# The four latent blocks of a hybrid layer run first and back to back; constants, cache loads and attention steps come later

## What was changed

- c0, c1, c2 and c3 are loaded and computed first, one after the other. c0 begins on the first of the four pieces of x, and its low-weight pass comes before its low-x pass.
- The query product qa follows; its transposition, the product `misc` and the query's sum of squares move behind x0. Slot 0 has no row chunks, and the chunks and steps of the attention move one slot later; z, gate and mla chunks are spread over the slots behind in other portions (the number of chunks is the same).
- The constants are issued by SyncE after c3 rather than by ScalarE at the start; the weights of `misc` and the angles after qa. SyncE no longer waits for the first piece of x.
- ScalarE and VectorE do the rows' work for query, step sizes, key rotation and decays within slots 0 and 1.
- GpSimd loads the transposed cache in slot 5 and the other copy of it in slot 9, with a semaphore of its own, rather than both as soon as the latents are normalised (slot 1 to 2).

```diff
 SLOTS = SB
-SLOT_CHUNKS = [[("rope", k) for k in range(4)], [("n0", k) for k in range(4)], [("n1", k) for k in range(4)],
-               [("C", k) for k in range(4)], [("C", k) for k in range(4, 8)]]
+
+
+def _rows(name, first, last):
+    return [(name, k) for k in range(first, last)]
+
+
+SLOT_CHUNKS = [[], _rows("rope", 0, 4), _rows("n0", 0, 4), _rows("n1", 0, 4), _rows("C", 0, 4), _rows("C", 4, 8)]
 for _i in range(4):
-    SLOT_CHUNKS.append([("uk%d" % (2 * _i), 0), ("uk%d" % (2 * _i + 1), 0), ("z0", _i)])
-SLOT_CHUNKS += [[("z0", k) for k in range(4, 8)], [("z1", k) for k in range(4)], [("z1", k) for k in range(4, 8)]]
-for _n in ("gs", "gm"):
-    SLOT_CHUNKS += [[(_n, k) for k in range(4)], [(_n, k) for k in range(4, 8)]]
-SLOT_CHUNKS += [[("uv0", k) for k in range(4)], [("uv1", k) for k in range(4)]]
-for _a, _b in ((0, 3), (3, 6), (6, 9), (9, 11), (11, 13), (13, 16)):
-    SLOT_CHUNKS.append([("mla", k) for k in range(_a, _b)])
+    SLOT_CHUNKS.append([("uk%d" % (2 * _i), 0), ("uk%d" % (2 * _i + 1), 0)] + _rows("z0", 2 * _i, 2 * _i + 2))
+SLOT_CHUNKS += [_rows("z1", 0, 4), _rows("z1", 4, 8), _rows("gs", 0, 4), _rows("gs", 4, 7), _rows("gs", 7, 8) + _rows("gm", 0, 3),
+                _rows("gm", 3, 5), _rows("gm", 5, 8), _rows("uv0", 0, 4), _rows("uv1", 0, 4)]
+for _a, _b in ((0, 3), (3, 7), (7, 10), (10, 13), (13, 16)):
+    SLOT_CHUNKS.append(_rows("mla", _a, _b))
 assert len(SLOT_CHUNKS) == SLOTS
 
-ORDER = [("c0", 0), ("c1", 0)] + [("qa", k) for k in range(4)] + [("c2", 0), ("c3", 0)]
+ORDER = [("c%d" % j, 0) for j in range(RB)] + [("qa", k) for k in range(4)]
 for _b in range(SLOTS):
     ORDER += [("x%d" % _b, 0)] + SLOT_CHUNKS[_b]
 ORDER += [("ssm", k) for k in range(16)] + [("out", k) for k in range(8)]
...
-SLOT_STEPS = {2: ["rope_tr"], 3: ["n0_tr", "ck0_tr"], 4: ["n1_tr", "ck1_tr"], 5: ["C_tr"], 6: ["uk_tr0", "uk_tr1"],
-              7: ["uk_tr2", "uk_tr3"], 8: ["uk_tr4", "uk_tr5"], 9: ["uk_tr6", "uk_tr7"], 10: ["cks_tr", "scores"],
-              11: ["B0_tr"], 12: ["pt0"], 13: ["pt1"], 14: ["pts", "olat"], 15: ["os_tr"], 17: ["uv0_tr"], 18: ["uv1_tr", "aown"],
-              19: ["E"], 20: ["sE"], 23: ["cb"]}
+SLOT_STEPS = {1: ["csum"], 2: ["tok"], 3: ["rope_tr"], 4: ["n0_tr", "ck0_tr"], 5: ["n1_tr", "ck1_tr"], 6: ["C_tr"],
+              7: ["uk_tr0", "uk_tr1"], 8: ["uk_tr2", "uk_tr3"], 9: ["uk_tr4", "uk_tr5"], 10: ["uk_tr6", "uk_tr7"],
+              11: ["cks_tr", "scores"], 12: ["B0_tr"], 13: ["pt0"], 14: ["pt1"], 15: ["pts", "olat"], 16: ["os_tr"],
+              18: ["uv0_tr"], 19: ["uv1_tr", "aown"], 20: ["E"], 21: ["sE"], 23: ["cb"]}
 X_LAG = 2
 
...
                 if s == 1:
                     for i in range(X_PIECES // 2, X_PIECES):
                         sp.dma_start(x0[:, x_piece(i), :], xT[:, x_piece(i), :]).then_inc(x_in[i], 16)
-                    sp.wait_ge(x_in[0], 16)
                 buffer = BUFFER_OF[s]
                 if LOADS_OF[s] > 1:
 
@@ -426,9 +430,13 @@
                 sp.dma_start(chunk(s), (wcore, wall)[src][i]).then_inc(raw_loaded[buffer], 16)
                 if s == 2:
                     sp.dma_start(xown[:], xo).then_inc(own_in, 16)
-                if s == 4:
+                if s == 3:
+                    sp.dma_start(con[:], consts).then_inc(const_in, 16)
                     sp.dma_start(vec[:], vecs).then_inc(const_in, 16)
                     sp.dma_start(cstate[:], stateC).then_inc(const_in, 16)
+                if s == 7:
+                    sp.dma_start(wmisc[:], misc).then_inc(misc_in, 16)
+                    sp.dma_start(cs[:], cossin).then_inc(misc_in, 16)
...
+                if n == 0:
+
+                    for k in range(KB):
+                        if k % (KB // X_PIECES) == 0:
+                            pe.wait_ge(x_hi, k // (KB // X_PIECES) + 1)
+                        pe.matmul(out, whi[:, h, column[k]], xh[:, k, :], start=k == 0, stop=False)
+                    pe.wait_ge(split_lo, 1)
+                    for k in range(KB):
+                        pe.matmul(out, wlo[:, slot, column[k]], xh[:, k, :], start=False, stop=False)
+                    for k in range(KB):
+                        if k % (KB // X_PIECES) == 0:
+                            pe.wait_ge(x_lo, k // (KB // X_PIECES) + 1)
+                        mm = pe.matmul(out, whi[:, h, column[k]], xl[:, k, :], start=False, stop=k == KB - 1)
+                    mm.then_inc(chunk_used, 1)
+                    return
                 for k in range(KB):
                     pe.matmul(out, whi[:, h, column[k]], xh[:, k, :], start=k == 0, stop=False)
-                pe.wait_ge(x_lo, X_PIECES)
                 for k in range(KB):
                     pe.matmul(out, whi[:, h, column[k]], xl[:, k, :], start=False, stop=False)
...
-                pe.wait_ge(kv_in, 48)
+                pe.wait_ge(kv_in, 32)
...
+                pe.wait_ge(ckk_in, 16)
...
-            pe.wait_ge(x_hi, X_PIECES)
-            split_block("c0")
-            split_block("c1")
-            pe.wait_ge(misc_in, 32)
-            for i in range(X_PIECES):
-                pe.wait_ge(x_in[i], 16)
-            out = opened("M", "misc")
-            for k in range(KB):
-                mm = pe.matmul(out[0:96, 0:T], wmisc[:, k, :], x0[:, k, :], start=k == 0, stop=k == KB - 1)
-            mm.then_inc(bank_done["M"], 1)
+            for j in range(RB):
+                split_block(f"c{j}")
             pe.wait_ge(own_in, 16)
             out = opened("T", "qa")
             for k in range(4):
@@ -707,27 +722,32 @@
                     mm = pe.matmul(out[W * e:W * e + W, :], xown[:, 2 * k + e, :],
                                    chunk(SEQ_OF["qa", k])[:, N * e:N * e + N], start=k == 0, stop=k == 3)
                 mm.then_inc(chunk_used, 1)
-            split_block("c2")
-            pe.wait_ge(const_in, 48)
-            wait_freed(pe, "T", "qa")
-            turn_rows("qa", qa_tm)
-            split_block("c3")
-            out = opened("M", "qsum")
-            pe.wait_ge(q_sq, 1)
-            for j in range(RB):
-                mm = pe.matmul(out[:, 0:W], ones, qsq[:, j, :], start=j == 0, stop=j == RB - 1)
-            mm.then_inc(bank_done["M"], 1)
             for b in range(SLOTS):
                 split_block(f"x{b}")
                 if b == 0:
+                    pe.wait_ge(const_in, 48)
+                    wait_freed(pe, "T", "qa")
+                    turn_rows("qa", qa_tm)
+                    pe.wait_ge(misc_in, 32)
+                    out = opened("M", "misc")
+                    for k in range(KB):
+                        mm = pe.matmul(out[0:96, 0:T], wmisc[:, k, :], x0[:, k, :], start=k == 0, stop=k == KB - 1)
+                    mm.then_inc(bank_done["M"], 1)
+                    out = opened("M", "qsum")
+                    pe.wait_ge(q_sq, 1)
+                    for j in range(RB):
+                        mm = pe.matmul(out[:, 0:W], ones, qsq[:, j, :], start=j == 0, stop=j == RB - 1)
+                    mm.then_inc(bank_done["M"], 1)
+                if b == 1:
                     pe.wait_ge(q_ready, 1)
-                if b == 1:
-                    latent_sum()
-                    steps_by_frame()
                 if b - X_LAG >= GROUPS:
                     turn_x(b - X_LAG)
                 for step in SLOT_STEPS.get(b, ()):
-                    if step in ("ck0_tr", "ck1_tr", "cks_tr"):
+                    if step == "csum":
+                        latent_sum()
+                    elif step == "tok":
+                        steps_by_frame()
+                    elif step in ("ck0_tr", "ck1_tr", "cks_tr"):
...
-            act.dma_start(wmisc[:], misc).then_inc(misc_in, 16)
-            act.dma_start(cs[:], cossin).then_inc(misc_in, 16)
-            act.dma_start(con[:], consts).then_inc(const_in, 16)
             hi(0)
             for i in range(X_PIECES):
                 f = x_piece(i)
                 act.wait_ge(x_in[i], 16)
                 act.copy(xh[:, f, :], x0[:, f, :]).then_inc(x_hi, 1)
             hi(1)
-            hi(2)
 
             def latent(j):
                 wait_bank(act, "A", f"c{j}")
@@ -897,34 +913,34 @@
                 act.activation(csq[:, j, :], src, ACT.Square)
                 act.copy(ckr[:, j, :], src).then_inc(free_of("A", f"c{j}"), 1)
 
-            latent(0)
-
-            act.wait_ge(dt_pre, 1)
-            act.activation(small[:, 0:1], vec[0:HEADS_SSM, V_ALOG:V_ALOG + 1], ACT.Exp)
-            link(act.activation(dt_a, dt_a, ACT.Exp))
-            act.activation(dt_a, dt_a, ACT.Ln, bias=1.0).then_inc(dt_ln, 1)
-            latent(1)
+            for j in range(RB):
+                latent(j)
+                hi(j + 2)
             evac("T", "qa", qa_tm[:])
-            hi(3)
-
-            evac("R", "qa", qa2[:].rearrange("p j e t -> p (j e t)"))
-            latent(2)
-            act.wait_ge(q_sum, 1)
-            act.activation(qsq[:], qaT[:], ACT.Square).then_inc(q_sq, 1)
-            hi(4)
```

(270 more changed lines are left out.)

## The program it belongs to

```python
proj = x @ lp['w_in']
gate_pre, z, xbc, dt_raw, q_a, kv_a = jnp.split(proj, IN_SPLITS, axis=-1)
xbc, conv_new = _causal_conv(xbc, conv_state, lp['conv_w'], lp['conv_b'])
dt = jax.nn.softplus(dt_raw + lp['dt_bias'])
...                                     # SSD scan over chunks, y_ssm = yg @ w_ssm_proj
q = (_rmsnorm(q_a) * lp['q_norm_g']) @ lp['w_q_b']
ckv, kpe = jnp.split(kv_a, [KV_RANK], axis=-1)
ckv = _rmsnorm(ckv) * lp['kv_norm_g']
kpe = _rope(kpe[:, :, None, :], pos)[:, :, 0, :]
...                                     # scores in the latent space, softmax, o_lat, w_uv
mix = (g_ssm * y_ssm + g_mla * y_mla) @ lp['w_out']
h = _layernorm(ALPHA * x + mix, lp['ln1_g'], lp['ln1_b'])
ff = jnp.square(jax.nn.relu(h @ lp['w_up'])) @ lp['w_down']
y = _layernorm(ALPHA * h + ff, lp['ln2_g'], lp['ln2_b'])
```

## Baseline

| | |
|---|---|
| time, median of 3 runs | 402.43 us (402.41 to 402.89) |
| span of the profiled execution, slowest core | 402.3 us (cores 391.3 to 402.3) |
| TensorE busy (PE) | 361.2 us, 90% |
| VectorE, ScalarE, GpSimd busy | 155.8, 115.7, 28.3 us |
| moved by DMA | 114.82 MB, mean 285 GB/s |
| chain that ended last | PE 73%, DMA 18%, ACT 3%, DVE 3% |
| TensorE's wait for the cast of x (first instruction) | 11.1 us |
| granted clock in 33.9 to 38.8 us, in 39.5 to 42.8 us | 0.65, 1.00 |
| 300 to 330 us: PE busy, DMA share, rate | 25.19 us, 1.01, 342 GB/s |

### Its profile

One profiled execution on the slowest core, in us unless ns is written; L12 is line 12 of the kernel. 1 busy time (PEld: TensorE's weight loads), 2 busy tenths in 40 slices (PEclk: granted clock), 3 DMA queues, 4 the chain that ended last, 5 costly groups with the idle time before them and its releaser, 6 DMA issues.

```text
span 402.3 us, 5410 instructions; the slowest of 8 cores (391.3 to 402.3 us)
## 1 busy us (share of the span) xinstructions
PE 361.2 (90%) x2154; PEld 204.2 (51%) x2154; DVE 155.8 (39%) x293; ACT 115.7 (29%) x240; POOL 28.3 (7%) x72
## 2 busy tenths in 40 slices
PE   0896999889999999999999999999997799987663
PEld 0866665567667456645697667456333233321110
DVE  3236774059644435331546798623010111101002
ACT  4127566053532046322434283003001000000001
POOL 0021013010211031000000110000000000000000
PEclk9998999989999999999999999655898599999998
DMA  8999899999999099954999999993699999999990
GB/s 232 316 318 358 237 299 342 290 336 345 330 333 293 5 270 297 310 170 124 315 322 323 331 330 290 305 326 117 209 310 344 341 347 304 324 343 342 348 303 37
DMA packets 31978, 114.82 MB, mean 285 GB/s; under 512 B 3760, under 2 KB 3904, under 8 KB 31696
## 3 DMA queue, kind: packets, MB, share of 16 engines
q1 hardware_dynamic: 30240, 108.24, 82.8%
q0 software_dynamic: 896, 4.00, 3.1%
q10 hardware_dynamic: 816, 2.23, 1.8%
HBM read 113.17 MB, written 1.29 MB: 284 GB/s over the span
## 4 chain that ended last, share of the span: by engine, by line
PE 73%; DMA 18%; ACT 3%; DVE 3%; SPq 1%; issue 1%
PE ps_T L471 26%; DMA wraw<-in_wall 8%; PE ps_A L457 8%; PE ps_A L460 6%; PE ps_A L463 6%; DMA wlate<-in_wall 4%; DMA wraw<-in_wcore 4%; PE ps_A L471 3%; PE ps_R L479 3%; PE ps_M L557 2%; PE ps_M L542 2%; PE ps_T L635 2%; DMA x<-in_xT 1%; PE ps_M L653 1%; PE ps_R L495 1%; PE ps_M L655 1%
## 5 line engine op out<-in xcount | busy, mean ns | idle before, releaser
L1094 DVE TENSOR_TENSOR wlo<-wraw,whi 128x1024 fp32r<-128x1024 f32 x28 | 34.2, 1222 | 68.6 <-ACT whi L875 68.6
L457 PE MATMUL ps_A<-xh,whi 128*128 128x288 f32 x224 | 39.4, 321 | 14.0 <-ACT xh L890 11.1
L1159 DVE SCALAR_TENSOR_TENSOR cv<-xp,vec,cv 128x292 f32<-128x292 f32 x72 | 37.6, 522 | 30.4 <-ACT cv L944 28.6
L457 PEld LDWEIGHTS ps_A<-xh,whi 128*128 128x128 f32 x224 | 32.6, 200 | 32.6 <-issue 20.4
L875 ACT CAST whi<-wraw 128x1024 fp32r<-128x1024 f32 x28 | 29.3, 1046 | 55.4 <-DMA wraw<-in_wcore 40.9
L471 PE MATMUL ps_T<-wraw,xown 128*64 128x512 f32 x160 | 37.2, 598 | 0.6 <-DMA wraw<-in_wcore 0.6
L460 PE MATMUL ps_A<-xl,whi 128*128 128x288 f32 x224 | 36.2, 307 | 0.0
L463 PE MATMUL ps_A<-xh,wlo 128*128 128x288 f32 x224 | 34.6, 297 | 0.0
L460 PEld LDWEIGHTS ps_A<-xl,whi 128*128 128x128 f32 x224 | 33.3, 200 | 0.0
L463 PEld LDWEIGHTS ps_A<-xh,wlo 128*128 128x128 f32 x224 | 31.8, 191 | 0.0
L1460 DVE TENSOR_SCALAR ff_tm<-ps_T 128x512 f32<-128x512 f32 x4 | 2.8, 692 | 51.6 <-PE ps_T L471 51.6
(11 more groups left out here) (292 smaller groups left out, 444.4 us busy)
## 6 DMA issues: line engine op xcount, KB each, us to landing
wraw<-in_wall SPq DMA_DIRECT2D x106, 512.0 KB, 9.7
wraw<-in_wcore SPq DMA_DIRECT2D x58, 512.0 KB, 9.0
wlate<-in_wall SPq DMA_DIRECT2D x34, 512.0 KB, 14.5
wlate<-in_wcore SPq DMA_DIRECT2D x6, 512.0 KB, 9.2
cacheT_s<-in_cacheT POOLq DMA_DIRECT2D x1, 1024.0 KB, 13.9
ckKc<-in_cacheK POOLq DMA_DIRECT2D x1, 1024.0 KB, 18.4
s_in<-in_stateS POOLq DMA_DIRECT2D x1, 1024.0 KB, 8.2
x<-in_xT ACTq DMA_DIRECT2D x2, 288.0 KB, 6.5
```

The costliest lines, as they stand in the source:

```text
L457: pe.matmul(out, whi[:, h, column[k]], xh[:, k, :], start=k == 0, stop=False)
L1094: tt(wlo[:, slot, :], wraw[:, slot, :], whi[:, n % HI_RING, :].bitcast(F32), ALU.subtract).then_inc(split_lo, 1)
L1159: stt(cv[:, u, :], xp[:, u, 1 + tap:1 + tap + CW], v1(V_CONVW + tap * SB + b), cv[:, u, :], ALU.mult, ALU.add).then_inc(tap_chain if tap < ...
```

## Expected

TensorE was taken to set the time around the change, transfers the end. Saving 7.2 us at the start, less about 1.8 us of wait, nets 5.4; less 0.4 for a new wait, 397.4 us, range 394.8 to 400.8.

## Measured

The kernel now needs 2.2% more time.

The changed kernel takes 412.59 us (median of 4 runs) against 402.66 us of the kernel before beside it: 1.0219 times the time before, 95% interval 1.0178 to 1.026. It is slower. The profiled execution has a span of 410.4 us on its slowest core (cores 401.9 to 410.4). TensorE's work is the same, 362.4 us busy against 361.2; 88% of the span and not 90%.

A forecast was written before the change was run, and what follows sets the result against it.

The forecast's parts named there:

- the later slots keep their work and the steps moved one slot later stay behind TensorE: Slots after the start: work unchanged, steps one slot later never hold TensorE up; no cost was put on them.
- The gain at the start: Start of the slots: 7.2 us saved, about 1.8 us back as a wait, net 5.4 us.
- The earlier start: First matmuls: c0 starts on the first piece of x, not at 11.08 us after all four; about 3 us gained.
- The wait for x0's weights: At x0, now ninth weight chunk: weights land near 28.2 us, TensorE is ready near 27.4; about 1.8 us lost.
- the old pause of 2.7 us and 1.5 us of slow matmuls: TensorE's stand at 30.3 us for the query rows and the slow matmuls after it: both should go.
- A new small wait: An allowance, with no place named, for a new wait: 0.4 us taken off the gain.
- The prediction's strongest way to a loss: Weights hold TensorE in the first slots, later decays and steps delay state-space outputs: 403.5 us; slower given chance 0.07.
- moving the cache loads relieves the weights: Later slots: loading the cache copies at other times eases the weight loads; no size given.
- a change at the start passes through to the end: From the start to the kernel's end: transfers start when TensorE frees buffers, so the gain passes nearly whole.

## Looking back

### Why the prediction was wrong

The prediction was a gain of 5 us, 397.4 us; the kernel took 412.59 us, 2.2% longer than before.

**The main cause of the measured outcome** is one wait of 8.7 us (5.5 to 9.6 us over the cores) in slot 10, where there was none. The change moves the attention steps one slot later. With that, slot 10 has TensorE turn x8, uk6 and uk7 through two PSUM banks, so uk7 needs the bank that VectorE empties of x8; and the score products, 16 us of TensorE without a weight chunk that used to follow right behind x10, come a slot later. VectorE's copy of x8 stands in its program behind the low part of x11, two blocks ahead, and that stands behind x11's weights. These landed at 127.1 us, some 5 us later than before the change; TensorE stood from 123.0 to 131.7 us, though the four row chunks that come before x11 needed none of it. The proof is by order alone: with only x11's cast and low part moved behind that copy, loads and work unchanged, the kernel took 1.0082 times the time before (1.0048 to 1.0116), not 1.0219, and the wait was 2.4 us. With x8 also turned behind the slot's row chunks and the end decays (the decay factors up to the last frame) made earlier it took 0.9958 times (0.9929 to 0.9987). The Trainium skill, "PSUM — Partial Sum Buffer", section "Engine vs sequencer instructions", says that the queues of ScalarE, VectorE and GpSimd are strictly first in, first out; the trace agrees: VectorE does nothing from 122.0 to 128.2 us, and its copy out of a bank that was full at 122.3 us stands behind the waiting instruction.

**The step that failed is that the later slots keep their work and the steps moved one slot later stay behind TensorE.** The amount of work was in fact the same (TensorE busy 362.4 against 361.2 us), but the steps did not stay behind it: the prediction put nothing on them, and did not look at which engine's queue a bank's release stands in, nor what it stands behind. They cost 8.7 us. The kernel before had the same late cast and the same low part in its slot 9 and paid nothing: its x11 cast began at 121.8 us, before x10's last matmul ended, slot 10 turned two blocks through the two banks and not three, and TensorE went on into the scores.

**The gain at the start was mis-sized, about 5.4 us forecast and 0.9 us measured** (median of the cores at the start of x1, at equal work). With the later waits taken out the changed kernel took 0.9958 times the time before, 1.7 us less of 405 and not 5.
- The earlier start held: 7.35 us for the first matmul where it was 11.08 (medians of the cores 8.6 and 12.0). But it waited 1.18 us for the second piece of x, and the next two passes took 2.12 us each where 1.23 is usual, so that c1 began at 15.0 us and not 17.4 (medians): 2.4 of the 3.4 us were left.
- The wait for x0's weights was seen but put at 1.8 us with no loss behind it; it was 2.46 us. They landed at 30.7 us, not 28.2. By then the DMA had moved 286 GB/s x 30.7 us = 8.8 MB, where 7.1 MB moved by 25 us in the kernel before and two chunks make 8.2 MB. The loads issued up to and with x0's weights are 7.8 MB by their sizes, so 1.0 MB of later loads had gone first; in the kernel before, when c2's landed, it was 0.4 MB. The Trainium skill, "DMA: Bandwidth & Descriptors", section "Queues, rings and completion order", has it that completion is not in order even within one issuing engine's DMAs. The trace agrees as far as these sums go; no run here isolates it.
- That the old pause of 2.7 us and 1.5 us of slow matmuls would go did not come true: they moved. TensorE stood 2.46 us for x0, and the second pass behind took 2.12 us, as after the old pause. These 4.2 us were moreover read from the slowest core alone: over the eight cores of the kernel before the old pause was 0.2 to 2.7 us, median 1.3, and passes of about 2 us stand behind it on only two of them, while the pause at x0 was 0.7 to 3.6 us, median 2.4, with such passes on two as well. In the kernel before the granted clock of 33.9 to 38.8 us, behind the old pause, is 0.65 on average, that is part of the time at the lower of its two levels.

**A new small wait was put at 0.4 us; in slot 2 one took 2.45 us**, with 1.4 us of slow matmuls behind it. The end decays, which TensorE turns there, came behind the rotation of the queries in VectorE's program. With them ahead of it the pause was 0.32 us and the sixteen matmuls behind took 3.65 us, not 5.06.

**The route to a longer time was named, but not its place or size.** The prediction's strongest way to a loss was weights that hold TensorE in the first slots and steps a slot later that delay the outputs of the state-space part, at 403.5 us. The largest loss stood in slot 10, long before those outputs, and the time was 412.59 us. Weights alone were not it: with the wait for x11 taken out of the queues, no wait of that size came back. Why x11's weights came at 127.1 and not about 121.8 us can be told from the bytes. They landed when DMA had moved 38.0 MB in both kernels (by 122 us before, by 127 us now), and by 70 us it had moved 21.0 MB before and 19.4 MB now. Of the 1.6 MB, 1.4 were lost in 40 to 70 us (238 against 266 GB/s in the first 20 us, then 257 against 341). With only the pause in slot 2 taken out DMA moved 8.8 MB in these 30 us, as before the change (8.7) and not 7.3, and x11 started some 3 us earlier. The old portions of row chunks changed nothing that can be measured.

**That moving the cache loads relieves the weights is not borne out.** The kernel before issued both copies at 61 to 62 us; the changed one issues them at 84 and 119 us, when the DMA share was 0.99 to 1.01 (every 10 us from 80 to 130), while it was only 0.75 in 50 to 60 us and 0.93 in 60 to 70. Loading the second 1 MB copy after x11 took about 1 us off the wait in slot 10. What the first copy costs in its new place no run shows.

**That a change at the start passes through to the end was right** in direction: from x12's start to the end it took 253.4 us before and 252.1 us after, so the 11.2 us lost by x12 (149.3 to 160.5 us, medians) are the 9.9 us of the result and about 1 us that the rest gave back.

### What to carry to other kernels

Where engines run fixed in-order programs, ask of every step that is moved which bank or buffer it now needs, which engine frees that, and what stands ahead of the freeing instruction in that engine's program; above all a prefetch step (a cast two blocks ahead) should stand behind what others wait for, not in front of it. Work of TensorE that takes no weights (the scores here, 16 us) hides late loads for the slot that it stands in, so moving it moves the slot that is exposed. When a forecast takes a pause away, check what holds the next step up, and look at the pause on every core: here the pause for the query rows only turned into one for x0's weights, and its 2.7 us were those of one core.

### What the runs showed of the hardware that was not expected

A pause can cost more than its length. The sixteen matmuls after the pause of 2.43 to 2.51 us in slot 2 took 5.06 to 6.31 us on the eight cores where 3.65 us is usual, and after a pause of 0.32 to 0.35 us in the same place they took 3.65 us on all of them. After the 5.5 to 9.6 us in slot 10 they took 4.76 to 6.10 us; on the slowest core, with 8.68 and 4.76 us, the granted clock was 0.76 in 132.7 to 137.3 us. The length alone does not decide it: with the cast of x11 moved the pause in slot 10 was 2.36 us on every core, and the sixteen matmuls behind took 3.65 us on two cores and 4.71 to 5.35 us on the six others.

In the first 31 us, where eleven buffers' loads are in flight at once, the chunk that was needed next landed when 8.8 MB had been moved, though it and all that was issued ahead of it are 7.8 MB; at 286 GB/s the difference is 3.5 us.
